# Seats dealt to partitions in snake order, and the loads and remainders of the last gate matrix put in another order

## The chip, the cores and the metric

The kernel runs on one core of a Trainium2 chip. The metric is the device time of one execution, in microseconds (us), as the median of several runs. The engines of the core work side by side, each through its own queue of instructions: PE (matmuls), DVE (vector), ACT (scalar), POOL (GpSimd) and SP, which here only issues transfers. The transfers are carried by 16 DMA engines. Each load that SP issues is cut into rows for all 16 of them, and is there when the last of the 16 has done its share.

## The reference

One decoder layer over 512 tokens of width 1024. The first half (projection, sparse attention, mLSTM, output projection, layer norm) is not touched by the change. What follows it is:

```python
    for i in range(DEPTH):
        ...
        g_sel = jnp.argmax(g_prob, axis=-1)
        ...
        top_w, top_i = lax.top_k(e_prob, TOP_K_EXPERTS)
        ...
        h = jax.nn.silu(jnp.einsum('nd,edf->nef', xt, e_gate[sl])) * jnp.einsum('nd,edf->nef', xt, e_up[sl])
        h = h * comb[:, g, :, None]
        y = y + jnp.einsum('nef,efd->nd', h, e_down[sl])
        ...
    x = _layer_norm(DEEPNORM_ALPHA * x + ffn, ln2_g, ln2_b)
    return x + jax.nn.sigmoid(x @ ple_gate_w) * (p_i @ ple_proj_w)
```

There are 32 experts. Each token takes two of them, so there are 1,024 pairs of token and expert. The reference's own router, on its own inputs, gives the experts between 103 and 6 tokens each: 103, 88, 71, 53, 49, 42, 40, 40, 38, 37, 34, 33, 33, 31, 29, 28, 28, 26, 25, 25, 23, 19, 18, 17, 17, 15, 14, 12, 11, 11, 8 and 6.

## The kernel before

**The expert stage** is a row of 41 items (`ITEM`). An item is one expert with 64 seats for its tokens, or a small item with 32 seats; nine experts have a second item for tokens 65 and on. For an item POOL gathers the tokens' rows of x1 (lines 819 and 824), PE turns them (line 2226), multiplies with the gate and up weights (line 2236, small items line 2252), turns the hidden values (lines 2284 and 2260) and multiplies with the down weights (line 2292, small items line 2269). ACT moves the outputs to `rows_x` (line 1110) and POOL scatters them into `pair_dram` (lines 837 and 830).

**Seats and partitions.** A token's place among its expert's tokens is its seat. The row `count_c` (line 774) holds 0 to 63 in order; a comparison with it gives the one-hot table `seat`, with which PE makes the row numbers for the indirect transfers. So the seat s sits in partition s, and the other half of its 4 KB row in partition 64 + s. In a small item a row is cut in four, and the quarters of seat s sit in partitions s, 32 + s, 64 + s and 96 + s. The rows of seats without a token are left out of the transfer by its bounds check.

**The expert weights** come in three pieces of 1 MB (q = 0, 1 for gate and up, q = 2 for down), 32 times three. Six rings of three buffers hold them; five experts (`F` in `PLACES`) are known beforehand and the other 27 (`LOADS`) wait for the sorted order of the experts. `BEHIND[n]` is the expert whose buffers n takes over. It is `None` for the first of `LOADS` only. The loop over `LOADS` (line 607) issues pieces 0 and 1 of an expert as the multiplications of the one before in the ring end, and piece 2 one turn later, after pieces 0 and 1 of the next expert.

**Behind the weights** SP issues `p_raw`, `proj_raw` (line 623) and quarters 0 and 1 of the gate matrix of the last step (line 626). It then waits for all scatters and issues the pair rows of token tile 0 (line 673), gate quarter 2 (line 675), the pair rows of tiles 1 to 3, and gate quarter 3 (line 676). Quarter 3 goes into the four buffers `x_got` for gathered tokens.

**The last stage** (`rest`) splits each gate quarter in two numbers: ACT rounds it (line 1118) and DVE takes the remainder (line 1797, `split_gate`). For each of four token tiles DVE adds the two expert outputs (line 1840), makes the norm (lines 1516 to 1535), and PE turns the tile in two halves of four blocks (line 2134). ACT copies the halves to `a_hi` (line 1157), DVE makes their low parts (line 1541), and PE multiplies with the four quarters (lines 1885 to 1887, 12 matmuls a quarter). The order on PE is turn(0), gate(0, 0), gate(0, 1), gate(0, 2), turn(1), gate(0, 3), gate(1, 0) and so on. Ahead of them PE makes the product of p and `ple_proj` (line 2145).

The queues are written out by hand; nothing is scheduled by a planner.

## Time and profile before

| | us |
|---|---|
| median of 3 runs | 651.04 (649.38 to 651.44) |
| the profiled execution | 649.64 |
| its span, first to last instruction | 647.9 |
| expert stage in it, PE from the first to the last item | 334.3 to 572.1 |
| last stage in it | 572.1 to 647.9 |

The span is 1.74 us shorter than the profiled execution's own time; that is what lies around it. Instants in this text are microseconds from the start of the span. A page of the profile gives the busy share in 40 slices; the views used below cut smaller windows out of the same execution.

### The profile page before, as it was taken

To read this page: it belongs to the slowest core of one execution; us is meant where nothing else is said; L and a number is where in the kernel's file an instruction comes from. 1 tells how busy PE (TensorE), PEld (TensorE's weight loads), DVE (VectorE), ACT (ScalarE), POOL (GpSimd) and SP (SyncE) were. 2 spreads that over 40 slices of the span, in tenths; PEclk is the share of its full clock that TensorE was granted. 3 is DMA by queue.
4 is the path that set the end of the run, shared out by engine and by line. 5 is a ranking of instruction groups with operands and counts; after the bars stand their busy time and mean duration, and the time that the engine had idled before them with its cause. 6 is when DMAs were issued, how large, how long until landed. Compare 5 with 4: busy or idle time off the path is not lost.

```text
span 647.9 us, 11767 instructions
## 1 busy us (share of the span) xinstructions
PE 607.1 (94%) x4589; PEld 441.4 (68%) x4589; DVE 360.0 (56%) x862; ACT 177.6 (27%) x351; POOL 167.1 (26%) x186
## 2 busy tenths in 40 slices
PE   8999999899999998999799999986699999979996
PEld 6868989687888877887665555554455555435885
DVE  6779999678978685859662112211111121129855
ACT  4673323334244243402101111110011111235221
POOL 2419181001010010521233333332234343110100
PEclk9999999899999998999999999997899999979999
DMA  7512433004003201097998999999999999957003
GB/s 244 213 53 66 178 109 136 1 33 180 1 2 103 110 2 64 30 380 290 402 370 319 416 414 417 418 415 419 415 419 416 417 416 418 403 198 322 1 2 133
DMA packets 30013, 151.33 MB, mean 234 GB/s; under 512 B 6588, under 2 KB 6868, under 8 KB 16000
## 3 DMA queue, kind: packets, MB, share of 16 engines
q1 hardware_dynamic: 24352, 142.10, 54.9%
q0 software_dynamic: 5600, 8.42, 3.5%
q8 instruction: 38, 0.62, 0.4%
q14 instruction: 23, 0.19, 0.1%
HBM read 146.67 MB, written 12.98 MB: 246 GB/s over the span
## 4 chain that ended last, share of the span: by engine, by line
PE 56%; DVE 12%; DMA 9%; issue 4%; ACT 1%; POOL 1%; SPq 1%; DVEq 0%; ACTq 0%
PE bank L2236 13%; PE bank L1885 7%; PE bank L1887 7%; PE bank L1886 7%; PE bank L2292 7%; DMA slots<-in_w_exp_dram 5%; DMA rows_x<-in_ple_gate_dram 4%; PE bank L2252 3%; PE bank L2226 2%; PE bank L2269 1%; PE bank L2008 1%; PE bank L1980 1%; DVE res L1359 1%; PE bank L1995 1%; PE bank L2186 1%
## 5 line engine op out<-in xcount | busy, mean ns | idle before, releaser
L1787 DVE COPY rows_x<-bank 128x128 f32<-128x128 f32 (+1 forms) x41 | 10.9, 267 | 181.0 <-PE bank L2284 103.3
L1885 PE MATMUL bank<-w_hi,a_hi 128*128 128x384 f32 (+1 forms) x240 | 88.8, 370 | 1.6 <-DVE a_lo L1541 1.6
L1887 PE MATMUL bank<-w_hi,a_lo 128*128 128x384 f32 (+1 forms) x240 | 87.1, 363 | 0.0
L1886 PE MATMUL bank<-w_lo,a_hi 128*128 128x384 f32 (+1 forms) x240 | 87.1, 363 | 0.0
L1885 PE MATMUL bank<-a_hi,w_hi 128*128 128x512 f32 (+1 forms) x176 | 68.8, 391 | 2.3 <-DVE a_lo L1541 1.5
L1886 PE MATMUL bank<-a_lo,w_hi 128*128 128x512 f32 (+1 forms) x176 | 66.9, 380 | 0.0
L1887 PE MATMUL bank<-a_hi,w_lo 128*128 128x512 f32 (+1 forms) x176 | 66.9, 380 | 0.0
L837 POOL DMA_INDIRECT pair_dram<-rows_x,row_put x26 | 26.4, 1015 | 103.1 <-ACT rows_x L1110 103.1
L1885 PEld LDWEIGHTS bank<-w_hi,a_hi 128*128 128x128 f32 x240 | 45.8, 191 | 7.1 <-DVE a_lo L1541 2.0
L2236 PE MATMUL bank<-raw,rows_x 128*64 128x256 f32 x416 | 47.7, 381 | 1.9 <-DMA raw<-in_w_exp_dram 1.4
L1887 PEld LDWEIGHTS bank<-w_hi,a_lo 128*128 128x128 f32 x240 | 45.5, 190 | 4.5
L1886 PEld LDWEIGHTS bank<-w_lo,a_hi 128*128 128x128 f32 x240 | 45.6, 190 | 4.3
L1110 ACT ACTIVATE rows_x<-bank 128x512 f32<-128x512 f32 (+1 forms) x41 | 21.3, 519 | 97.0 <-PE bank L2292 72.9
L2236 PEld LDWEIGHTS bank<-raw,rows_x 128*64 128x64 f32 x416 | 29.7, 137 | 21.9 <-issue 6.1
L1105 ACT ACTIVATE pa<-bank 128x128 f32<-128x128 f32 (+1 forms) x41 | 10.6, 259 | 114.9 <-PE bank L2236 92.7
L1885 PEld LDWEIGHTS bank<-a_hi,w_hi 128*128 128x128 f32 (+1 forms) x176 | 31.9, 181 | 12.5 <-issue 2.6
L714 POOL TENSOR_TENSOR w_lo<-raw,w_hi 128x1024 fp32r<-128x1024 f32 x12 | 29.6, 2472 | 27.9 <-ACT w_hi L895 27.9
L1887 PEld LDWEIGHTS bank<-a_hi,w_lo 128*128 128x128 f32 (+1 forms) x176 | 31.8, 181 | 6.6
L1886 PEld LDWEIGHTS bank<-a_lo,w_hi 128*128 128x128 f32 (+1 forms) x176 | 31.9, 181 | 5.7
L741 POOL TENSOR_TENSOR small<-small 128x4 f32<-128x4 f32 x4 | 4.4, 1103 | 112.7 <-DVE small L1402 112.7
L819 POOL DMA_INDIRECT y<-x_dram,row_got x26 | 26.8, 1031 | 25.4 <-DVE row_put L1706 17.8
L2292 PE MATMUL bank<-raw,rows_x 128*64 128x512 f32 x104 | 26.9, 641 | 6.0 <-issue 5.5
(302 smaller groups left out, 1114.0 us busy)
## 6 DMA issues: line engine op xcount, KB each, us to landing
raw<-in_w_exp_dram SPq DMA_DIRECT2D x45, 1024.0 KB, 21.3
slots<-in_w_exp_dram SPq DMA_DIRECT2D x24, 1024.0 KB, 23.5
pa<-in_w_exp_dram SPq DMA_DIRECT2D x21, 1024.0 KB, 19.0
raw<-in_w_in_dram SPq DMA_DIRECT2D x19, 512.0 KB, 3.7
raw<-in_w_wide_dram SPq DMA_DIRECT2D x4, 1536.0 KB, 7.1
raw<-in_w_out_dram SPq DMA_DIRECT2D x4, 1024.0 KB, 7.7
rows_x<-in_w_exp_dram SPq DMA_DIRECT2D x4, 1024.0 KB, 17.7
raw<-pair_dram SPq DMA_DIRECT2D x8, 512.0 KB, 8.7
```

Source lines behind the costliest of these rows:

```text
L714: g.tensor_tensor(ring(w_lo, i), raw[:, r * PW:(r + 1) * PW], ring(w_hi, i).bitcast(F32), ALU.subtract).then_inc(s_wlo, 1)
L819: g.indirect_dma_start(out=x_got[s], out_offset=None, in_=x1_halves, in_offset=bass.IndirectOffsetOnAxis(ap=row_got[:, c:c + 1], axis=0), ...
L837: g.indirect_dma_start(out=pair_halves, out_offset=bass.IndirectOffsetOnAxis(ap=row_put[:, c:c + 1], axis=0), in_=y_out[s], in_offset=None ...
L1110: a.activation(y_out[s][:, 0:width], bank[4 + s % 2][:, 0:width], ACT.Copy).then_inc(s_outa, 1)
L1787: v.tensor_copy(ht[:, 0:width], bank[1][:, 0:width]).then_inc(s_ht, 1)
L1885: t_.matmul(o, lh, rh, start=first, stop=False)
L1886: t_.matmul(o, lh, rl, start=False, stop=False)
L1887: return t_.matmul(o, ll, rh, start=False, stop=last)
L2226: mm = t_.transpose(bank[2 + s % 2][:, c * P:(c + 1) * P], x_got[s][:, c * P:(c + 1) * P], ident[:, :])
L2236: mm = t_.matmul(gu_bank[par][f * SEATS:(f + 1) * SEATS, 0:2 * P], xt[par][:, at_:at_ + SEATS], expert_rows(s, q)[:, c, f * 2 * P:(f + 1) ...
L2252: mm = t_.matmul(o, xt[par][:, at_:at_ + HALF], cols, start=q == 0 and c == 0, stop=q == 1 and c == 3)
L2292: mm = t_.matmul(bank[4 + par][half * SEATS:(half + 1) * SEATS, :], ht[:, f * SEATS:(f + 1) * SEATS], expert_rows(s, 2)[:, 2 * half + f, : ...
```

## The change

**Seats.** `count_c` is filled by two iotas instead of one. Within each half of 32 partitions, partition 4a + 2b + r now holds the seat a + 16b for r = 0 and 15 - a + 16b for r = 1, so the partitions 0, 1, 2, 3 hold the seats 0, 15, 16, 31, and partitions 4 to 7 the seats 1, 14, 17, 30. POOL has one more instruction, and the waits on its counter `s_rc` are one higher.

**First load.** Piece 2 of the first of `LOADS` is issued right behind its pieces 0 and 1. All others keep their turn.

**Gate quarter 3** is issued by SP once all tokens are turned (`s_xt`), ahead of the wait for the scatters and so ahead of all pair rows.

**Remainders.** DVE makes the remainder of quarter 2 behind the two low halves of tile 0, no longer ahead of the first sum of tile 1. The last step of tile 0's norm is made in two halves, and PE turns each half as it is there.

```diff
-                    if i:
-                        m = LOADS[i - 1]
-                        if BEHIND[m] is not None:
-                            sp.wait_ge(s_dn, LAST[BEHIND[m]] + 1)
-                        load(before, SLOT[m], 2)
+                    if BEHIND[n] is None:
+                        load(e, SLOT[n], 2)
+                    elif BEHIND[LOADS[i - 1]] is not None:
+                        sp.wait_ge(s_dn, LAST[BEHIND[LOADS[i - 1]]] + 1)
+                        load(before, SLOT[LOADS[i - 1]], 2)
...
+            sp.wait_ge(s_xt, ITEMS)
+            sp.dma_start(gate_raw[3], d["ple_gate"][3, :, :]).then_inc(s_quarter[3], 16)
             sp.wait_ge(s_gu, 2 * ITEMS)
             sp.wait_ge(s_dn, ITEMS)
...
                     sp.dma_start(gate_raw[2], d["ple_gate"][2, :, :]).then_inc(s_quarter[2], 16)
-            sp.dma_start(gate_raw[3], d["ple_gate"][3, :, :]).then_inc(s_quarter[3], 16)
...
-            g.iota(count_c, pattern=[[1, SEATS]], base=0, channel_multiplier=0, **flags).then_inc(s_rc, 1)
+            dealt = count_c.rearrange("p (h a b r) -> p r h a b", h=2, a=8, b=2)
+            g.iota(dealt[:, 0], pattern=[[HALF, 2], [1, 8], [16, 2]], base=0, channel_multiplier=0, **flags)\
+                .then_inc(s_rc, 1)
+            g.iota(dealt[:, 1], pattern=[[HALF, 2], [-1, 8], [16, 2]], base=15, channel_multiplier=0, **flags)\
+                .then_inc(s_rc, 1)
...
+            def norm_scale_halves():
+                dve.wait_ge(s_ln2, 1)
+                dve.wait_ge(s_rs2, 1)
+                for c in (slice(0, 512), slice(512, DM)):
+                    v.scalar_tensor_tensor(out=mine[:, 0, c], in0=mine[:, 0, c], scalar=rs8[:, 0:1], in1=ln_b[:, c],
+                                           op0=ALU.mult, op1=ALU.add).then_inc(s_ln2, 1)
...
+                    if t == 1:
+                        split_gate(2)
                     expert_sum(t, 1)
...
-                    norm_scale(t, s_ln2, s_rs2)
                     if t == 0:
-                        split_gate(2)
+                        norm_scale_halves()
+                    else:
+                        dve.wait_ge(s_ln2, 2 * t + 2)
+                        norm_scale(t, s_ln2, s_rs2)
                     if t == 1:
                         split_gate(3)
...
-                        pe.wait_ge(s_ln2, 2 * t + 2)
-                        turn_tile(t, turned_2, s_x2t, s_x2lo)
+                        if t:
+                            pe.wait_ge(s_ln2, 2 * t + 3)
+                            turn_tile(t, turned_2, s_x2t, s_x2lo)
+                        else:
+                            for half in range(2):
+                                pe.wait_ge(s_ln2, 2 + half)
+                                for k in range(4):
+                                    mm = t_.transpose(turned_2[half][:, k * P:(k + 1) * P],
+                                                      mine[:, 0, (4 * half + k) * P:(4 * half + k + 1) * P], ident[:, :])
+                                mm.then_inc(s_x2t, 1)
```

The queue of SP at the first of `LOADS`, before. Line 607 reads an expert's number, the `ISA` rows are register work, and `pa` is the ring of the sixth buffer:

```order
L573 DMA pa<-in_w_exp_dram 128x2048
L573 ISA
L573 DMA pa<-in_w_exp_dram 128x2048
L607 TENSOR_LOAD order
L607 ISA x2
L573 ISA
L573 DMA raw<-in_w_exp_dram 128x2048
L573 ISA
L573 DMA raw<-in_w_exp_dram 128x2048
L573 ISA
L573 DMA pa<-in_w_exp_dram 128x2048
```

And the same place in the changed kernel:

```order
L573 DMA pa<-in_w_exp_dram 128x2048
L573 ISA
L573 DMA pa<-in_w_exp_dram 128x2048
L573 ISA
L573 DMA pa<-in_w_exp_dram 128x2048
L607 TENSOR_LOAD order
L607 ISA x2
L573 ISA
L573 DMA raw<-in_w_exp_dram 128x2048
L573 ISA
L573 DMA raw<-in_w_exp_dram 128x2048
```

The third load of `pa` has moved ahead of two loads of `raw` that wait for PE.

The queue of DVE in the last stage, from the remainders of quarters 0 and 1 to the second sum of tile 1, before:

```order
L1797 TENSOR_TENSOR w_lo<-rows_x,w_hi 128x2048 x2
L1840 SCALAR_TENSOR_TENSOR res<-raw,small,res 128x1024 x2
L1516 BN_STATS small<-res 128x6 x2
L1522 BN_AGGR small<-small 128x2
L1524 TENSOR_SCALAR small<-small 128x1
L1528 SCALAR_TENSOR_TENSOR res<-res,small,pa 128x1024
L1535 SCALAR_TENSOR_TENSOR res<-res,small,pa 128x1024
L1797 TENSOR_TENSOR w_lo<-y,w_hi 128x2048
L1840 SCALAR_TENSOR_TENSOR res<-raw,small,res 128x1024
L1541 TENSOR_TENSOR a_lo<-bank0,a_hi 128x4x128
L1541 TENSOR_TENSOR a_lo<-bank1,a_hi 128x4x128
L1840 SCALAR_TENSOR_TENSOR res<-raw,small,res 128x1024
```

And now, with the line numbers of the changed kernel:

```order
L1809 TENSOR_TENSOR w_lo<-rows_x,w_hi 128x2048 x2
L1852 SCALAR_TENSOR_TENSOR res<-raw,small,res 128x1024 x2
L1521 BN_STATS small<-res 128x6 x2
L1527 BN_AGGR small<-small 128x2
L1529 TENSOR_SCALAR small<-small 128x1
L1533 SCALAR_TENSOR_TENSOR res<-res,small,pa 128x1024
L1804 SCALAR_TENSOR_TENSOR res<-res,small,pa 128x512 x2
L1852 SCALAR_TENSOR_TENSOR res<-raw,small,res 128x1024
L1546 TENSOR_TENSOR a_lo<-bank0,a_hi 128x4x128
L1546 TENSOR_TENSOR a_lo<-bank1,a_hi 128x4x128
L1809 TENSOR_TENSOR w_lo<-y,w_hi 128x2048
L1852 SCALAR_TENSOR_TENSOR res<-raw,small,res 128x1024
```

The remainder with `y` as its source has moved behind three instructions, and one instruction over 1024 columns is now two over 512.

The queue of SP behind the expert weights, before:

```order
L673 DMA raw<-pair_dram 128x1024 x2
L675 DMA y<-in_ple_gate_dram 128x2048
L673 DMA raw<-pair_dram 128x1024 x6
L676 DMA y<-in_ple_gate_dram 128x2048
L680 DMA out_dram<-pa 128x512 x8
```

And now:

```order
L667 DMA y<-in_ple_gate_dram 128x2048
L675 DMA raw<-pair_dram 128x1024 x2
L677 DMA y<-in_ple_gate_dram 128x2048
L675 DMA raw<-pair_dram 128x1024 x6
L681 DMA out_dram<-pa 128x512 x8
```

The load of quarter 3 has moved from behind the pair rows to their front.

## Rows read from the trace of the kernel before

**Rows 1.** The page: span, then the chain that ended last by line.

```profile
span 647.9 us, 11767 instructions
...
PE bank L2236 13%; PE bank L1885 7%; PE bank L1887 7%; PE bank L1886 7%; PE bank L2292 7%; DMA slots<-in_w_exp_dram 5%; DMA rows_x<-in_ple_gate_dram 4%; PE bank L2252 3%; PE bank L2226 2%; PE bank L2269 1%; PE bank L2008 1%; PE bank L1980 1%; DVE res L1359 1%; PE bank L1995 1%; PE bank L2186 1%
```

**Rows 2.** The chain that ended last, 540 to 606: start, us, what.

```profile
551.59 28.72 DMA rows_x<-in_ple_gate_dram
580.33 1.92 ACT w_hi L1118
```

**Rows 3.** Busy time by window; the last two numbers are DMA share and GB/s.

```profile
350.00:560.00 210.00, 195.73 (x2131) 114.09 (x2127) 39.10 (x112) 29.90 (x75) 71.59 (x71) 0.97 1.02 417
561.00:579.00 18.00, 13.36 (x174) 7.08 (x163) 1.35 (x6) 3.77 (x8) 3.56 (x4) 0.86 0.58 238
339.00:345.00 6.00, 5.84 (x51) 3.52 (x49) 1.23 (x5) 0.56 (x2) 1.73 (x2) 1.00 0.59 193
```

**Rows 4.** DMA share (tenths) and GB/s, 540 to 600 in slices of 1.5 us.

```profile
DMA  9999999999999988888654331038999999999100
GB/s 421 426 410 415 410 418 426 415 426 426 415 431 396 440 374 374 369 371 325 268 213 183 137 134 77 36 87 358 385 393 393 421 418 421 423 431 404 76 0 0
```

**Rows 5.** Page: queue of indirect transfers: packets, MB, share of 16 engines.

```profile
q0 software_dynamic: 5600, 8.42, 3.5%
```

**Rows 6.** Order of time, SP's queue: start, us, line, transfer.

```profile
332.45 0.91 SPq L573 DMA_DIRECT2D pa<-in_w_exp_dram  x2
342.16 2.05 SPq L573 DMA_DIRECT2D raw<-in_w_exp_dram  x2
344.39 4.30 SPq L573 DMA_DIRECT2D pa<-in_w_exp_dram  x3
350.92 0.33 SPq L573 DMA_DIRECT2D raw<-in_w_exp_dram  x1
...
357.96 2.06 SPq L573 DMA_DIRECT2D raw<-in_w_exp_dram  x2
...
578.93 0.81 SPq L673 DMA_DIRECT2D raw<-pair_dram  x2
```

**Rows 7.** Order of time, PE: start, us, line, count, idle time before it.

```profile
442.63 3.68 PE L2292 MATMUL bank<-raw,rows_x 128*64 128x512 f32 x8 [5.49 <-issue]
...
571.00 1.07 PE L2269 MATMUL bank<-raw,rows_x 128*32 128x256 f32 x16 [1.12 <-DVE rows_x L1787]
575.00 1.22 PE L2145 MATMUL bank<-pa 128*128 128x512 f32 x1 [2.92 <-DMA pa<-in_ple_proj_dram]
```

**Rows 8.** Order of time, POOL: the wait in the first half, and the last scatter.

```profile
285.84 1.52 POOL L803 TENSOR_TENSOR small<-small 128x1 f32<-128x1 f32 x1 [7.97 <-DVE small L1524]
...
573.28 0.98 POOL L830 DMA_INDIRECT pair_dram<-rows_x,row_put  x1 [1.47 <-ACT rows_x L1110]
```

**Rows 9.** Order of time, DVE in the last stage.

```profile
582.28 2.29 DVE L1797 TENSOR_TENSOR w_lo<-rows_x,w_hi 128x2048 fp32r<-128x2048 f32 x1 [0.32 <-ACT w_hi L1118]
584.49 2.68 DVE L1840 SCALAR_TENSOR_TENSOR res<-raw,small,res 128x1024 f32<-128x1024 f32 x2
...
591.84 2.28 DVE L1797 TENSOR_TENSOR w_lo<-y,w_hi 128x2048 fp32r<-128x2048 f32 x1
...
602.38 2.28 DVE L1797 TENSOR_TENSOR last_lo<-y,last_hi 128x2048 fp32r<-128x2048 f32 x1
```

**Rows 10.** Order of time, PE and ACT in the last stage.

```profile
592.17 1.03 PE L2134 MATMUL bank<-ident,res 128*128 128x128 f32 x8
592.96 1.41 PE L2186 MATMUL bank<-w_hi 128*128 128x512 f32 x5
595.98 0.50 PE L1885 MATMUL bank<-w_hi,a_hi 128*128 128x512 f32 x1 [1.61 <-DVE a_lo L1541]
...
604.32 1.04 PE L2134 MATMUL bank<-ident,res 128*128 128x128 f32 x8
...
592.87 1.09 ACT L1157 ACTIVATE a_hi<-bank 128x512 fp32r<-128x512 f32 x2 [0.36 <-PE bank L2134]
```

More of the change, by code:

```diff
@@ L790, in _ @@
             g.memset(quarter_row, -4.0).then_inc(s_rc, 1)
-            pool.wait_ge(s_rc, 15 + FIX)
+            pool.wait_ge(s_rc, 16 + FIX)
             for q in (1, 2, 3):
@@ L794, in _ @@
                                 pattern=[[0, 1]], channel_multiplier=-1).then_inc(s_rc, 1)
-                pool.wait_ge(s_rc, 15 + FIX + q)
+                pool.wait_ge(s_rc, 16 + FIX + q)
             g.affine_select(out=half_row, in_=half_row, compare_op=ALU.is_gt, fill=-1.0, base=SEATS, pattern=[[0, 1]],
@@ L809, in _ @@
             g.memset(y_flat[:, 0:GW], 0.0).then_inc(s_rc, 1)
-            pool.wait_ge(s_rc, 21 + FIX)
+            pool.wait_ge(s_rc, 22 + FIX)
             x1_halves = x1_dram.rearrange("t (h c) -> (t h) c", h=2)
@@ L1612, in _ @@
             dve.wait_ge(s_rb, 16)
-            dve.wait_ge(s_rc, 20 + FIX)
+            dve.wait_ge(s_rc, 21 + FIX)
             step(v.tensor_tensor(logit, bank[0][:, 0:NT * 36].rearrange("p (t c) -> p t c", t=NT),
@@ L2192, in places @@
                 pe.wait_ge(s_cho, 1)
-                pe.wait_ge(s_rc, 20 + FIX)
+                pe.wait_ge(s_rc, 21 + FIX)
                 for t in range(NT):
```

## The prediction, made before the changed kernel was run

> **What bounds the kernel now.** I read the chain of waits first. Between 551.59 and 580.33 it is a transfer: a load of the gate matrix is issued, and ACT can round it only 28.7 us later [rows 2]. A load of 1 MB at 417 GB/s [rows 3] takes 2.5 us, so this one stood behind some ten others. PE leads the chain by line [rows 1], but the busy time by window says what sets its pace: from 350 to 560 the 16 DMA engines are busy throughout (a full window reads 1.02), while PE is idle for 210 - 195.7 = 14.3 us [rows 3]. One of those waits is the 5.49 us ahead of the down product at 442.63 [rows 7]. In the expert stage and up to the gate quarters the transfers are the bound.
>
> The slices from 540 on show how the queue ends [rows 4]. The share does not drop at once. It goes down in steps from about 561 to 579, and over these 18 us it is 0.58 [rows 3]. Engines run out of work one after another, and a load counts only when the last of its 16 shares has landed. Every 1 MB load gives each engine the same eight rows of 8 KB. What can be uneven is the indirect traffic, 8.42 MB [rows 5], since empty seats are always the high ones.
>
> Behind 580.33 the path is ACT's rounding (1.92), DVE's remainder of quarter 1 and the two sums from 584.49 [rows 2, 9], the norm, PE's turn at 592.17, and from 595.98 on PE, nearly without a gap [rows 10].
>
> **The seats.** The snake gives each group of four neighbouring partitions one seat out of each run 0 to 7, 8 to 15, 16 to 23 and 24 to 31. If the work were even, what was done from 561 to 579, 18 x 0.58 = 10.4 us of share, would take 10.4 / 1.02 = 10.2 us and end at 571.2 instead of about 579: 7.8 us earlier. From below: zero, if seats have nothing to do with it. From above: 8.7 us, if the landing at 580.33, 1.3 us behind the last busy slice, moves with the mean of the engines and not with the slowest. A second way to the number is a count over the 41 items with the tokens per expert. Suppose engine e of eight serves partitions 4e to 4e + 3 and the same 32 further on, and eight more engines do so for the upper 64. Then the fullest engine has 752 KB both ways, the emptiest 288 KB, the mean 512 KB. At 417 / 16 = 26.1 GB/s that is 29.5, 11.3 and 20.1 us: a spread of 18.2 us, where the slices show 18. After the snake the same count gives 20.4 at most and 19.8 at least. I take 7.8 less 0.5 for unevenness from elsewhere that the trace can't separate: **7.3 us**.
>
> The Trainium skill, "DMA: Bandwidth & Descriptors", section on the descriptor swizzle, has engines served by just such groups, engine = 8 * (partition >> 6) + ((partition >> 2) & 7), for a direct transfer of 1 MB. By it the gain would be the count's 29.5 - 20.4 = 9.1 us and the time 639.0; no row here shows which engine took which row. The same page says that DMA engines 7 and 15 are usually slower than the others, which would speak for a smaller gain; the rows can't tell it.
>
> **Piece 2 of the first load.** From 339 to 345 the share is 0.59 [rows 3]: 6 x (0.98 - 0.59) = 2.3 us are unused, because SP has sent two loads at 332.45 and waits for PE until 342.16; piece 2 goes at 344.39 [rows 6]. Now it goes at 333.4 and fills 2.5 us of the gap. That pays only if the queue doesn't run dry later. The next long pause of SP is from 350.92 to 357.96. Six loads are sent from 342.16 to 351 [rows 6], 6 x 2.5 = 15.0 us from about 344, so up to 359 and, with the items' rows, to some 361; a load sent at 357.96 moves data about 2 us later, as the one of 342.16 does. With one load less the queue ends at about 358.6 to 359.8, against 359.9. So 1.0 to 2.3 us, and I take **2.0 us**, as the indirect rows fill the rest. The third load passes two loads that wait for PE, and delays neither.
>
> **PE in the expert stage.** The transfers end 9.3 us earlier; PE must follow. It has 14.3 us of idle time up to 560, [rows 3], and between 560 and 575 it waits for weights again [rows 7]. So it can, and the last weights stay the bound of its last down product at 571.00.
>
> **Quarter 3 in front.** It is sent when the last tokens are turned, about 9 us ahead of the last down product, and lies directly behind quarter 1 in the queue. Quarter 1 lands at 580.3 - 9.3 = 571.0, quarter 3 at 573.5. The last scatter was issued at 573.28 and the pair rows at 578.93, 5.65 us later [rows 6, 8]; now at 564.0 and 569.6. They queue behind quarter 3: 512 KB each, 1.25 us, so at 574.8 and 576.0. DVE is ready for the first sum at 584.49 - 9.3 = 575.2 and for the second at 576.5. The load costs nothing, with 0.4 us to spare. Without that cover it would cost up to its 2.5 us. Quarter 2, sent behind the first pair, lands near 578.5; its remainder started at 591.84 behind a rounding of 1.9 us [rows 2, 9], so it is wanted by 580.6 at the earliest.
>
> **The remainder of quarter 2.** It takes 2.28 us between the norm (591.9) and the sum of tile 1 [rows 9]. Moved, the two low halves come 2.2 us earlier for DVE. But ACT has its two copies ready only at 593.4 and 593.96 [rows 10], and PE has its five idle products up to 594.37. With the first half turned 0.6 us earlier, gate(0, 0) starts at 594.3 and not at 595.98: 1.6 us. Most of it is lost again. DVE works without pause up to the remainder of quarter 3, which ends at 602.38 + 2.28 = 604.66 [rows 9]; its work is the same in another order, plus 0.1 us for two instructions in place of one and some 0.2 us of waiting for ACT's copies, for which the moved remainder was the cover. So it ends at 605.0. PE would turn tile 1 at 602.7 and then wait for it; gate(0, 3) started at 604.32 + 1.04 = 605.36. **0.3 us** are left, between -0.5 (if ACT's copies come later than here) and 0.7 (605.36 - 604.66). From there PE is the bound, and no wait of DVE lies on the path.
>
> **The second iota** costs POOL some 0.2 us near 273, ahead of an idle time of 7.97 us [rows 8]: nothing.
>
> **The sum.** 7.3 + 2.0 + 0.3 = 9.6 us. The profiled execution goes from 649.64 to 640.0, its span from 647.9 to 638.3. The four executions known (649.38, 649.64, 651.04, 651.44) have the mean 650.4, 0.6 under the median of the three; from it I get **640.8 us**.
>
> **Rivals.** (1) *The steps of the dry-out come from the engines, not from the seats.* For it: nothing in the rows ties an engine to a seat. Against: the count's 18.2 us. Then 2.3 us are left: 648.1. Chance 0.12. (2) *The engines take the rows in another grouping*, for instance eight neighbouring partitions, so that the snake evens out only within each 32. By the count the spread before would be 32 us, which speaks against it, and the snake would take 5.8 us off the fullest engine; for a grouping in between I take half of my term, 3.7 us, and get 644.4. Chance 0.15. (3) *All terms at their upper ends*: 8.7 + 2.3 + 0.7 and PE's product of p at the full clock (the granted clock was 0.86 from 561 to 579 [rows 3]), as it no longer stands still before it: 638.0 or a little less. Chance 0.11. (4) *Slower: quarter 3 stands in front of the pair rows with nothing to cover it.* If seats and the early load bring nothing, the queue is busy up to 579 as now, quarter 3 lands 2.5 us behind quarter 1, and the pair rows behind it. It decides from the point where the first pair rows land later than 584.49; they then land up to 2.5 us later than now, and DVE's order gives back nothing: 1.6 us more, 652.0. Chance 0.05. The forecast keeps 0.57.
>
> **How the numbers follow.** About 0.3% (2 us) is what a measurement of this kernel can tell from no change. The likeliest case has its own range from 638.3 (9.1 for the seats and 0.7 for the order) to 643.5 (unevenness of 2 us left, 1.0 for the early load). The range for 8 in 10 goes on to rival 2 and to most of rival 3, and up to rival 1: 637.0 to 648.3. Rivals 1 and 4 and the edges between them make up the chances of no change and of slower: 0.06 and 0.05.
>
> **What would show it.** In the profile after: the share from 550 on falls within 2 or 3 us instead of 18; the gate load's issue to landing is some 20 us, not 28.7; the hole at 339 to 345 is filled; PE's 5.49 us at 442 is gone or short; the first sum stands near 575.2; DVE's remainder of quarter 3 is waited for by PE. It would be wrong if the share still falls in steps over more than 10 us, if the hole comes back near 358, or if the first sum waits for `pair_dram`.

## The result: 3.4 us by the medians, 5.4 us in one pair of profiles from the first gather on, 9.6 were forecast

The changed kernel takes 646.29 us (median of 14 runs, 643.25 to 647.53). In the same comparison the kernel before takes 649.73 us (14 runs, 648.41 to 654.17). The ratio is 0.9935, its 95% interval 0.992 to 0.9951. So the medians are 3.4 us apart, and the ratio puts the gain at 4.2 us, between 3.2 and 5.2; the forecast of 640.8 us lies 5.5 us under the measured time, though that time is inside the range given.

The profiled execution of the changed kernel has a span of 645.3 us (before 647.9 [rows 1]) and a time of 647.05. Its indirect transfers still move 8.42 MB in 5600 packets.

**Two points to count from.** The spans differ by 2.6 us only, but the first half of the program blurs that number. The first gather of the expert stage is the first DMA_INDIRECT of POOL in it. Here it is in the trace of before and then of after (start, us, line, transfer, idle time ahead):

```profile
329.38 1.26 POOL L819 DMA_INDIRECT y<-x_dram,row_got  x1 [17.81 <-DVE row_put L1706]
```

```profile
332.19 1.26 POOL L824 DMA_INDIRECT y<-x_dram,row_got  x1 [17.78 <-DVE row_put L1711]
```

The first half of the two programs is the same but for a small iota that POOL makes in an idle time, and yet the changed kernel is 2.8 us late at 332.19. Over the thirteen profiled executions of this study this instant lies anywhere from 328.4 to 333.5. Of the 2.8 us, 2.0 are there in the first ten microseconds: ACT's rounding of the second block of `xT` waits for its load. Before, then after:

```profile
6.87 1.06 ACT L1026 ACTIVATE a_hi<-res 128x1024 fp32r<-128x1024 f32 x1 [0.78 <-DMA res<-in_xT_dram]
```

```profile
8.83 1.06 ACT L1031 ACTIVATE a_hi<-res 128x1024 fp32r<-128x1024 f32 x1 [2.77 <-DMA res<-in_xT_dram]
```

In the thirteen traces this rounding starts between 6.4 and 8.8, and the four in which it starts before 7.0 (before, all but the seats, the late piece, and the second run of the seats and the early piece) have the four earliest first gathers. Two of these four have the new seats, so the new seats alone don't make the first half late.

From here on every instant is therefore also given **counted from the first gather of its own trace**, written as +us. From there the end is at 647.9 - 329.4 = +318.5 before and at 645.3 - 332.2 = +313.1 after: 5.4 us gained. This is one pair of traces. A second profile of the changed kernel, below, ends at +312.3. The 5.4 lies a little outside the interval of the ratio, so it serves to find where time went, and not as the size of the gain.

**Where they come from.** ACT's rounding of gate quarters 0 and 1 after (the second of them answers to the 580.33 of [rows 2]):

```profile
574.44 1.91 ACT L1123 ACTIVATE w_hi<-rows_x 128x2048 fp32r<-128x2048 f32 x1 [4.07 <-DMA rows_x<-in_ple_gate_dram]
576.95 1.91 ACT L1123 ACTIVATE w_hi<-rows_x 128x2048 fp32r<-128x2048 f32 x1 [0.60 <-DMA rows_x<-in_ple_gate_dram]
```

Quarter 1 has landed at 576.95 - 332.19 = +244.8, before at 580.33 - 329.38 = +251.0. That is 6.2 us, where 9.3 were forecast. The share of the DMA engines in tenths and the GB/s from 540 on, in slices of 1.5 us as in [rows 4]:

```profile
DMA  9999999999999999999999965788999999810000
GB/s 407 437 396 408 425 415 437 421 426 432 415 407 418 431 426 424 423 391 415 419 433 426 413 271 213 257 213 202 393 423 410 418 415 423 322 74 0 0 0 0
```

The long slope is gone: no slice under 391 GB/s up to 574.5, then a fall within 3 us. Behind it quarter 3 and, from their issue at 576.87 on, the pair rows are under way. In the window 561 to 579 the share is 0.92 and no longer 0.58 [rows 3]. The rows behind it, on DVE, on the chain and in SP's queue:

```profile
581.29 1.29 DVE L1852 SCALAR_TENSOR_TENSOR res<-raw,small,res 128x1024 f32<-128x1024 f32 x1
583.78 1.28 DVE L1852 SCALAR_TENSOR_TENSOR res<-raw,small,res 128x1024 f32<-128x1024 f32 x1 [1.20 <-DMA raw<-pair_dram]
```

```profile
571.14 5.60 DMA pair_dram<-rows_x,row_put
...
577.25 6.51 DMA raw<-pair_dram
583.78 1.30 DVE res L1852
```

```profile
561.59 0.34 SPq L667 DMA_DIRECT2D y<-in_ple_gate_dram  x1
576.87 1.26 SPq L675 DMA_DIRECT2D raw<-pair_dram  x2
```

In this trace the chain no longer runs over the gate quarters. It goes through the last scatter and the pair rows, and DVE waits 1.20 us for the second of them: a new wait, behind quarter 3. The first sum is at +249.1 (581.29) against +255.1 (584.49 [rows 9]), so 6.0 us early, and the second at +251.6 against +256.5, only 4.9 early. In the last stage PE turns tiles 0 and 1 at

```profile
589.44 1.23 PE L2402 MATMUL bank<-ident,res 128*128 128x128 f32 x8 [3.01 <-DVE res L1804]
...
600.67 1.06 PE L2150 MATMUL bank<-ident,res 128*128 128x128 f32 x8 [0.39 <-DVE res L1540]
602.78 0.50 PE L1901 MATMUL bank<-last_hi,a_hi 128*128 128x512 f32 x1 [1.05 <-DVE last_lo L1809]
```

which is +257.3 and +268.5, against +262.8 and +274.9 (592.17 and 604.32 [rows 10]). 5.5 and 6.4 us early; of the 6.4 gate(0, 3), PE's products with quarter 3 for tile 0, gives a part back at once, since it waits 1.05 us for the remainder of quarter 3. At the end 5.4 are left.

**What holds the last scatter.** It was issued at +243.9 before (573.28 [rows 8]) and at +239.0 after (571.14): 4.9 us, and not 9.3. PE is why. Here is its busy time from the end of its last long wait for weights (3.15 us before, 4.32 after) to the end of the last down product, before and then after (after the time, PE comes first; the last two numbers are DMA share and GB/s):

```profile
468.63:572.07 103.44, 99.96 (x1129) 56.62 (x1129) 17.50 (x54) 16.88 (x41) 33.56 (x33) 0.99 0.99 407
467.65:569.92 102.27, 100.62 (x1129) 56.69 (x1129) 17.52 (x54) 16.88 (x41) 33.02 (x33) 0.98 1.02 417
```

Of the 3.5 us that PE stood idle before, 1.65 are left, all of them short waits for DVE to hand over the hidden values; it waits for no weights any more. PE leaves its last long wait 3.8 us earlier (+135.5 in place of +139.2) and needs 1.2 us less from there, which but for rounding makes the 4.9. Behind the scatter stand its landing and the pair rows.

### The profile page after: what moved, and what is told of

It reads as the page before. It is cut to its first block and busy times, and to the rows that moved or that the text cites. A ratio compares the mean times of both kernels' runs of the same rounds, so it can differ in the third digit from the quotient of the medians.

```text
span 645.3 us, 11769 instructions
## 1 busy us (share of the span) xinstructions
PE 603.5 (94%) x4589; PEld 439.8 (68%) x4589; DVE 360.6 (56%) x863; ACT 177.4 (27%) x351; POOL 167.8 (26%) x187
## 3 DMA queue, kind: packets, MB, share of 16 engines
q0 software_dynamic: 5600, 8.42, 3.6%
## 5 line engine op out<-in xcount | busy, mean ns | idle before, releaser
L2252 PEld LDWEIGHTS bank<-raw,rows_x 128*64 128x64 f32 x416 | 30.0, 138 | 20.4 <-issue 5.8
L824 POOL DMA_INDIRECT y<-x_dram,row_got x26 | 26.8, 1031 | 25.4 <-DVE row_put L1711 17.8
```

The lines of the kernel that those rows point to most:

```text
L824: g.indirect_dma_start(out=x_got[s], out_offset=None, in_=x1_halves, in_offset=bass.IndirectOffsetOnAxis(ap=row_got[:, c:c + 1], axis=0), ...
L2252: mm = t_.matmul(gu_bank[par][f * SEATS:(f + 1) * SEATS, 0:2 * P], xt[par][:, at_:at_ + SEATS], expert_rows(s, q)[:, c, f * 2 * P:(f + 1) ...
```

## The experiments

All medians below are set against runs of the kernel before taken beside them on the same chip. The noise of the first half is in the medians as well; a difference of under 1.5 us between two variants is not told apart by them, and there the traces are read from the first gather.

### The seats alone, and all but the seats

The kernel before with the two iotas, nothing else:

```diff
-            g.iota(count_c, pattern=[[1, SEATS]], base=0, ...)
+            dealt = count_c.rearrange("p (h a b r) -> p r h a b", h=2, a=8, b=2)
+            g.iota(dealt[:, 0], pattern=[[HALF, 2], [1, 8], [16, 2]], base=0, ...)
+            g.iota(dealt[:, 1], pattern=[[HALF, 2], [-1, 8], [16, 2]], base=15, ...)
```

> The kernel before with the snake order of seats alone. Theory A (the seats make nearly all of the gain, the early load none, the order on DVE about 0.5 us, quarter 3 in front costs about 1 us): 5 to 6 us under the kernel before, ratio about 0.992, DMA share still falling by steps but over some 5 us. Theory B (the seats give less than they seem, the early load gives its 2 us): 2 to 3 us under, ratio 0.996.

Measured: 644.77 us against 650.32, ratio 0.992 (0.9894 to 0.9947). And the changed kernel with the one iota of before:

> The changed kernel with seats 0 to 63 in order again. Theory A: within 0.5 us of the kernel before (quarter 3 in front of the pair rows against the order on DVE), the dry-out again over 18 us. Theory B: 2 to 3 us under the kernel before.

Measured: 648.77 us against 650.32, ratio 0.9981 (0.9961 to 1.0001). The DMA slices from 540 on, of the seats alone:

```profile
DMA  9999999999999999999999762069999999999200
GB/s 424 429 400 428 399 414 436 421 410 426 437 410 404 430 427 418 434 404 404 426 418 422 307 256 113 1 186 328 382 344 374 401 415 426 418 445 388 87 0 0
```

With the seats alone the queue is full up to 573 and empty at 577.5. And of all but the seats:

```profile
DMA  9999999999999989998765433149999999930000
GB/s 418 426 413 404 425 409 426 429 423 421 415 415 426 410 369 380 399 426 328 322 254 213 180 142 145 79 142 363 393 418 401 410 421 418 418 145 16 0 0 0
```

Here the fall is the old one, in steps from about 567 to 579, as in [rows 4]. The landing of quarter 1, in the seats alone and in all but the seats:

```profile
578.23 1.91 ACT L1122 ACTIVATE w_hi<-rows_x 128x2048 fp32r<-128x2048 f32 x1 [0.76 <-DMA rows_x<-in_ple_gate_dram]
```

```profile
579.90 1.91 ACT L1119 ACTIVATE w_hi<-rows_x 128x2048 fp32r<-128x2048 f32 x1 [0.70 <-DMA rows_x<-in_ple_gate_dram]
```

Their first gathers are at 333.48 and 328.92: +244.7 and +251.0. The seats alone give the whole of the 6.2 us, everything else together gives nothing there. All ten profiles with the new seats (without the other deal of the next section) have quarter 1 landed between +244.2 and +245.4, with a mean of +244.8, and both profiles with the old ones at +251.0. From the first gather to the end the seats alone take 6.3 us off, the rest 0.5; together, in the changed kernel, they take off 5.4 in one profile and 6.2 in another, so the rest adds nothing to the seats. This settles rival 1: the steps of the dry-out come from the seats. It also names the miss. The fall still takes some 4.5 us, in the view of the seats alone:

```profile
573.00:577.50 4.50, 4.18 (x10) 2.01 (x11) 0.00 (x0) 1.91 (x1) 0.92 (x1) 1.00 0.55 225
```

The prediction's own arithmetic makes 4.5 x (1.02 - 0.55) / 1.02 = 2.1 us of unevenness of that, and 7.8 less the 6.2 measured makes 1.6, where 0.5 was allowed. Where this remainder comes from is open: the count over the items leaves 0.6 us between the engines.

Even with quarter 3 behind the pair rows, as here, the landing of quarter 1 isn't alone on the path any more. The chain of the seats alone:

```profile
572.94 5.43 DMA pair_dram<-rows_x,row_put
578.51 3.88 DMA raw<-pair_dram
```

The pair rows have landed at 582.39, and DVE, which comes from quarter 1, starts the first sum at 582.41. The two paths meet there, and a still earlier landing of quarter 1 would have moved nothing. In other profiles with quarter 3 behind, the chain takes the one path or the other.

That a part of the gain is there long before the end is seen at PE's wait for weights in the middle of the stage, before at 442.63 [rows 7]. In the seats alone it ends at 444.88, in all but the seats at 442.12, and in after at

```profile
443.11 3.68 PE L2308 MATMUL bank<-raw,rows_x 128*64 128x512 f32 x8 [5.25 <-issue]
```

From the first gather these are +113.3 before, +110.9 after, +111.4 with the seats alone and +113.2 without them. Some 2 of the 6.2 us are there at that point, nearly all of the seats' making. The wait itself stays at 5.2 to 5.5 us: PE moves forward with its weights.

### Another deal, to test which partitions share an engine

Within each half of 32 the seats are dealt so that groups of eight neighbouring partitions get equal work and groups of four don't: of eight partitions the first four get seats from 0 to 15, the other four from 16 to 31.

```diff
-            dealt = count_c.rearrange("p (h a b r) -> p r h a b", h=2, a=8, b=2)
+            dealt = count_c.rearrange("p (h a w b r) -> p w b r h a", h=2, a=4, w=2, b=2)
...
```

(with eight iotas of base 16w + 8b + 7r and step 1 or -1 for the eight values of w, b and r)

> The changed kernel with another order of seats: groups of eight neighbouring partitions get one seat out of each run 0 to 3, 4 to 7 and so on, but within the eight the first four hold the seats of 0 to 15 and the next four those of 16 to 31. Theory A (an engine serves four neighbouring partitions and the same four 32 further on): counted over the items, half of the engines carry 25.3 us of indirect rows and half 14.8 us, so the DMA share falls in two steps some 10 to 13 us apart, and gate quarter 1 lands about 5 us later than in the changed kernel. Rival (an engine serves eight neighbouring partitions): 29.4 and 10.8 us, 19 us between the steps, and quarter 1 lands 9 us later.

Measured: one run of 650.30 us beside runs of before of 650.41, and this trace:

```profile
DMA  9999999999999999999976654437999999992000
GB/s 412 425 413 411 422 406 421 431 418 423 421 412 434 410 429 415 429 415 431 369 332 280 251 219 203 174 137 270 380 382 385 393 399 418 423 418 120 0 0 0
```

```profile
331.98 1.26 POOL L825 DMA_INDIRECT y<-x_dram,row_got  x1 [19.33 <-DVE row_put L1712]
```

```profile
580.86 1.91 ACT L1124 ACTIVATE w_hi<-rows_x 128x2048 fp32r<-128x2048 f32 x1 [0.62 <-DMA rows_x<-in_ple_gate_dram]
```

The slope is back, over 12 us from 568.5 to 580.5, and quarter 1 lands at +248.9, 4.1 us behind the changed kernel. The count over the items by groups of four partitions says 25.4 us for the fullest engine against 20.4, so 5.0 later. By groups of eight this deal is no worse than the other: the same count gives 29 us for the fullest engine here and 30 in the changed kernel, so quarter 1 would not have landed later at all. (The 9 us later that the expectation gives its rival compares the count by eights with the changed kernel's by fours, and is wrong.) So the engines do take groups of four neighbouring partitions, and rival 2 falls. There is one run and one profile of this deal, but its +248.9 lies 3.5 us outside all ten with the other one. The Trainium skill's "DMA: Bandwidth & Descriptors", in "The descriptor swizzle", gives just these groups for a direct transfer; by this run's 4.1 us the groups of four hold for gathers and scatters that leave rows out, too.

### Piece 2 of the first load at its old turn, and with the seats alone

The changed kernel with the old block of six lines in the loop over `LOADS`:

```diff
-                    if BEHIND[n] is None:
-                        load(e, SLOT[n], 2)
-                    elif BEHIND[LOADS[i - 1]] is not None:
-                        sp.wait_ge(s_dn, LAST[BEHIND[LOADS[i - 1]]] + 1)
-                        load(before, SLOT[LOADS[i - 1]], 2)
+                    if i:
+                        m = LOADS[i - 1]
+                        if BEHIND[m] is not None:
+                            sp.wait_ge(s_dn, LAST[BEHIND[m]] + 1)
+                        load(before, SLOT[m], 2)
```

> The changed kernel with piece 2 of the first load at its old turn. Theory A: same time as the changed kernel within 0.3 us, although the hole at the start of the expert stage is back: the changed kernel loses the 2.3 us again when SP pauses for PE and the queue runs low. Theory B: 2 us slower than the changed kernel.

Measured: 645.45 us against 650.32, ratio 0.993 (0.9905 to 0.9955); the changed kernel had 646.29 and later 645.78. Quarter 1 has landed at +245.1, after +244.8. The end of this profile is at +314.7, though, 1.6 us behind the changed kernel's; that loss arises behind quarter 1, at the pair rows, and is taken up in the next section. And the other way round, the kernel before with the two iotas and the early piece, no other change:

> The snake order of seats and the early load alone. Against e1: the hole at the start of the expert stage is filled, the queue runs low 7 and 20 us later, and quarter 1 lands at most 0.5 us earlier counted from the first gather; time equal within the measurement. Rival: 2 us faster than e1.

Measured: 644.57 us against 650.41, ratio 0.9903 (0.9878 to 0.9928); end at +311.7, with the seats alone +312.2. The same kernel once more, last of the experiments, ends at +312.7. The landing of quarter 1 says it best, since all that the piece can give must pass there: in the seven profiles with the new seats and the early piece its mean is +244.8, and in the three with the new seats and the late piece it is +244.8 too. So the early piece is worth 0 within some 0.5 us, not 2.0. Its effect on the transfers is seen when the same 30 us are cut out of both traces in windows of 6 us, the first at +10. The last two numbers of a row are the DMA share and GB/s. Before:

```profile
339.40:345.40 6.00, 5.84 (x49) 3.38 (x47) 1.13 (x4) 0.56 (x2) 1.33 (x2) 1.00 0.59 193
345.40:351.40 6.00, 6.00 (x91) 3.42 (x87) 1.11 (x3) 1.42 (x3) 2.06 (x2) 1.00 0.98 354
351.40:357.40 6.00, 6.00 (x66) 3.77 (x64) 1.11 (x3) 0.66 (x2) 2.30 (x3) 1.00 1.02 423
357.40:363.40 6.00, 6.00 (x47) 3.30 (x45) 1.18 (x3) 0.88 (x2) 1.79 (x2) 1.00 1.02 409
363.40:369.40 6.00, 5.83 (x83) 3.30 (x82) 0.84 (x3) 0.88 (x2) 2.04 (x2) 1.00 1.02 420
```

After:

```profile
342.20:348.20 6.00, 5.92 (x51) 3.38 (x47) 1.20 (x4) 0.56 (x2) 1.36 (x2) 1.00 0.97 352
348.20:354.20 6.00, 6.00 (x91) 3.45 (x89) 1.11 (x3) 1.40 (x3) 2.06 (x2) 1.00 0.98 347
354.20:360.20 6.00, 6.00 (x66) 3.77 (x62) 1.11 (x3) 0.68 (x3) 2.27 (x3) 1.00 0.99 397
360.20:366.20 6.00, 6.00 (x47) 3.31 (x45) 1.18 (x3) 0.88 (x2) 1.83 (x2) 1.00 0.98 330
366.20:372.20 6.00, 5.84 (x80) 3.27 (x79) 0.84 (x3) 0.88 (x2) 2.04 (x2) 1.00 0.98 379
```

The hole is filled: 352 GB/s where there were 193. But the later windows give it back, 330 and 379 where there were 409 and 420. The five rows add up to (193 + 354 + 423 + 409 + 420) x 6 us = 10.8 MB before and (352 + 347 + 397 + 330 + 379) x 6 us = 10.8 MB after. The work on PE is the same in each window, and SP's loads into buffers that PE sets free start at the same instants: +12.8 for the first two in both, +21.5 before and +21.6 after for the three sent last. SP's queue shows the same total: ten weight loads of 1 MB up to +31 in both, in groups of 2, 2, 3 and 3 before [rows 6] and of 3, 2, 2 and 3 after:

```profile
335.24 1.42 SPq L573 DMA_DIRECT2D pa<-in_w_exp_dram  x3
344.99 2.05 SPq L573 DMA_DIRECT2D raw<-in_w_exp_dram  x2
350.32 1.20 SPq L573 DMA_DIRECT2D pa<-in_w_exp_dram  x2
353.75 9.09 SPq L573 DMA_DIRECT2D raw<-in_w_exp_dram  x3
```

Before and after differ in the seats too, but the seats don't make this pattern. Where both have them, the same windows read 180, 371, 424, 409 and 422 GB/s with the seats alone and 354, 347, 405, 344 and 381 with the early piece: 10.8 and 11.0 MB, a difference of 0.4 us at the full rate.

A load sent earlier fills a hole only by taking from the queue what it would have worked on later. The hole did not come back as a hole near 358, which the prediction named as the sign to look for; it came back as a lower rate at a share that still reads 0.98. Why the engines read busy at 330 GB/s was not tried.

### Quarter 3 behind the pair rows again

The changed kernel with SP's load of quarter 3 where it was before:

```diff
-            sp.wait_ge(s_xt, ITEMS)
-            sp.dma_start(gate_raw[3], d["ple_gate"][3, :, :]).then_inc(s_quarter[3], 16)
             sp.wait_ge(s_gu, 2 * ITEMS)
...
                     sp.dma_start(gate_raw[2], d["ple_gate"][2, :, :]).then_inc(s_quarter[2], 16)
+            sp.dma_start(gate_raw[3], d["ple_gate"][3, :, :]).then_inc(s_quarter[3], 16)
```

> The changed kernel with gate quarter 3 sent behind all pair rows as in the kernel before. Theory A: the second sum no longer waits for pair rows, 0.5 to 1.2 us faster than the changed kernel. Theory C (the pair rows are late because of the last scatter's landing alone, and quarter 3 has landed by then): no difference.

Measured: 644.27 us against 650.32, ratio 0.9919 (0.989 to 0.9949). DVE has both sums in one piece, with no wait:

```profile
579.62 2.67 DVE L1851 SCALAR_TENSOR_TENSOR res<-raw,small,res 128x1024 f32<-128x1024 f32 x2
```

With its first gather at 330.39 the sums are at +249.2 and +250.6, and the end at +312.3, 0.8 us ahead of the changed kernel. The same kernel and the changed one were run once more beside each other:

> The changed kernel itself, beside the next two on one chip. 0.9935 of the kernel before in its first measurement; counted from the first gather its profile is 5.4 us under that of before. If the first half of the kernel is only late by chance in some executions, the offset of the first gather differs from profile to profile without relation to the change, and the ratio here lies between 0.991 and 0.994.

> The changed kernel with quarter 3 behind the pair rows again (e4): same time as e10 within 0.5 us, 0.8 us faster than the changed kernel.

Measured: 645.78 us for the changed kernel (ratio 0.9917, 0.9885 to 0.9949) and 643.75 with quarter 3 behind (0.9899, 0.9875 to 0.9923), both against 650.45. The medians again lie 2 us apart, but the intervals overlap, and this time the traces don't show the loss: the changed kernel's two sums stand together,

```profile
581.19 2.68 DVE L1852 SCALAR_TENSOR_TENSOR res<-raw,small,res 128x1024 f32<-128x1024 f32 x2
```

and its end is at +312.3 against +312.1. So this pair doesn't bear out the 0.8 us that the expectation repeats. The kernel with the late piece, which has quarter 3 in front as well, waits more:

```profile
580.65 2.68 DVE L1852 SCALAR_TENSOR_TENSOR res<-raw,small,res 128x1024 f32<-128x1024 f32 x2 [1.88 <-DMA raw<-pair_dram]
```

It ends at +314.7, against +311.9 for the same kernel with quarter 3 behind (the next section). Of these 2.8 us, 1.2 are there when the last scatter is issued (+240.7 against +239.5), another 1.3 until the pair rows are issued: from the scatter to the issue of the pair rows it takes 6.7 us here, and 5.4 to 5.7 in the seven profiles with the new seats and quarter 3 behind. How much of that is quarter 3's doing one profile can't say.

So of three profiles with the new seats and quarter 3 in front two have a sum that waits 1.2 to 1.9 us for `pair_dram`, and one has none. Of the seven with it behind five have no wait, and two wait 0.17 and 0.47 us. Quarter 3 in front of the pair rows goes with an end that is 0.2, 0.8 and 2.8 us later in the three pairs of profiles; by the medians its cost is not told apart from zero. No profile shows a gain from it, and PE starts on quarter 3 last of all.

### DVE's order alone

The kernel of the last section (quarter 3 behind) with the first piece at its old turn too; what is left of the change are the seats and the order on DVE and PE.

> The snake order of seats and the new order of DVE and PE in the last stage, without the early load and with quarter 3 behind. Against e1: gate(0, 0) starts 1.5 us earlier behind the second sum, and the end 0.3 to 0.5 us earlier, since gate(0, 3) waits for DVE. Rival: the whole 1.5 us stays.

Measured: 645.2 us against 650.41, ratio 0.9921 (0.99 to 0.9943). From the first gather (331.87) the end is at +311.9, against +312.2 with the seats alone. That is the 0.3 us forecast, but it isn't clear of the noise. From the start of the first sum to the end, the four profiles with the old order take 63.1 to 63.4 us, and seven with the new one, in which the second sum doesn't wait by itself, take 62.9 to 63.5. The mechanism does show. From the first sum to gate(0, 0), PE's first product of the stage, it is 9.4 us in place of 11.5, so 2.1 us earlier (1.5 expected). It is lost again: from turn to turn tile 0 has 11.2 us (12.1 before) and tile 1 has 13.2 (11.9 before), the difference being the wait for the remainder of quarter 3 that the row at 602.78 of after shows.

### The remainder on POOL

If DVE's remainders set the pace of tiles 0 and 1, POOL, idle there, could make the one of quarter 2.

```diff
+                    if t == 0:
+                        pool.wait_ge(s_ghi, 3)
+                        g.tensor_tensor(gate_lo[2], gate_raw[2], gate_hi[2].bitcast(F32), ALU.subtract)\
+                            .then_inc(s_ylo, 1)
...
-                    if t == 1:
-                        split_gate(2)
```

> The changed kernel with quarter 3 behind the pair rows and the remainder of quarter 2 made by POOL, behind its first inverse root, in place of DVE. If DVE's unbroken row of work up to the remainder of quarter 3 is what takes the gain of the moved remainder back, gate(0, 3) now follows the turn of tile 1 at once, and the kernel is 1 to 1.7 us faster than e4. Rival (DVE is slowed by POOL's work beside it, or the norm of tile 1 is late anyway): no faster than e4.

Measured: 648.24 us against 650.41, ratio 0.9963 (0.9946 to 0.998), and against the same kernel without this step (quarter 3 behind) 3.9 us later from the first gather to the end. POOL's row, then DVE's and PE's:

```profile
586.96 4.48 POOL L889 TENSOR_TENSOR w_lo<-y,w_hi 128x2048 fp32r<-128x2048 f32 x1
```

```profile
587.07 5.59 DVE L1807 SCALAR_TENSOR_TENSOR res<-res,small,pa 128x512 f32<-128x512 f32 x2 [0.53 <-POOL small L807]
```

```profile
592.14 1.94 PE L2403 MATMUL bank<-ident,res 128*128 128x128 f32 x8 [5.95 <-DVE res L1807]
```

The expected gain of 1 to 1.7 us doesn't come; the expectation's rival, DVE slowed by POOL, does. The two halves of the norm's last step take 5.59 us in place of 1.41, and the view of that line alone shows how they share it (ns, min/median/max):

```profile
L1807 DVE SCALAR_TENSOR_TENSOR res<-res,small,pa x2: 741/2832/4923, 587.1 to 591.9; 128x512 f32<-128x512 f32 x2
```

The first half takes 4,923 ns (the second starts at 591.9), the second 741 ns. The first starts 0.1 us behind POOL's instruction and ends at 592.0, 0.6 us behind POOL's end at 591.4.

### The seats and the early piece, once more

> Seats and early load again (e8). If quarter 3 in front of the pair rows costs 1 us and the order on DVE and PE gives 0.3 us, it is 0.7 us faster than the changed kernel, counted from the first gather 311.7 against 313.1 us; the medians should differ by 0.5 to 1.5 us. Rival: e8 was a lucky set of runs and the two have the same time.

Measured: 643.03 us against 650.45, ratio 0.9896 (0.987 to 0.9922), end at +312.7, where the changed kernel beside it has +312.3. The six measurements of kernels with the seats and with quarter 3 behind (the two of this section, two of the changed kernel with quarter 3 behind, the seats alone, and DVE's order) have medians from 643.03 to 645.2 and ends from +311.7 to +312.7. The best to keep is one of them; which one the runs don't tell. The two with the seats and the early piece alone have the lowest ratios, 0.9903 and 0.9896, against 0.9935 and 0.9917 of the changed kernel. In the head-to-head of this last comparison the difference is 645.78 - 643.03 = 2.75 us, with intervals that overlap and traces that say 0.3 us the other way. The rival, that the two have the same time, isn't excluded.

## Why the prediction was wrong

In short: 9.6 us were forecast and 3.4 to 5.4 came. The prediction put the early piece at 2.0 us where it gives nothing clear of the noise, the seats at 7.3 us where they give 6.2, and it let the last scatter move with the transfers by 9.3 us where PE let it move by 4.9, which used up the cover for quarter 3 in front of the pair rows.

**What bounds the kernel: right for most of the stage, wrong for its end.** The transfers set the pace of the first part, and PE's idle times moved with the weights. "PE must follow. So it can, and the last weights stay the bound of its last down product" failed. The 14.3 us of idle time up to 560 lie mostly ahead of 468.63; behind it there were 3.5, and with the new seats PE is the bound from there on, with no wait for weights. That the 5.49 us at 442 would be gone or short was wrong too: it is 5.25, since both ends of the wait moved. And the gate loads' issue to landing, forecast at some 20 us, has a median of 26.7 (28.6 before), as SP sends them earlier too.

**The seats: mechanism right, term mis-sized.** 7.3 us were forecast, 6.2 came (+251.0 to +244.8, the same in the changed kernel and with the seats alone). The step was "7.8 less 0.5 for unevenness": about 1.6 are left, and the fall over 4.5 us in the seats' trace shows 2.1. The count's own upper end, 9.1 us, was further off. The Trainium skill, "DMA: Bandwidth & Descriptors", section "The descriptor swizzle", gives the groups for which that count was made; the grouping holds here, and the 9.1 us don't.

**Piece 2: wrong.** 2.0 us were forecast, nothing clear of the noise came. The step that failed is the sum of six loads that kept the queue busy to 358.6. It treated the queue as full at the rate of 417 GB/s as soon as it isn't empty. The windows of before already had 354 GB/s in the 6 us behind the hole, at a share of 0.98. The lower bound of 1.0 should have been 0: all but the first three loads of these 30 us are set by the buffers that PE sets free, and piece 2 doesn't change their number.

**Quarter 3 in front: wrong by its margin.** "Costs nothing, with 0.4 us to spare" moved the last scatter and the landing of quarter 1 by the same 9.3 us. They did not move alike. The last scatter went by 4.9 us, to where PE's own work allows it, and quarter 1 went by 6.2. So DVE, which follows quarter 1, was ready 1.1 us sooner after the issue of the pair rows than before: 581.29 - 576.87 = 4.4 us against 584.49 - 578.93 = 5.6 us [rows 6, 9]. That is more than the margin of 0.4. With the seats alone, and quarter 3 behind, the pair rows already land just as DVE is ready. In the changed kernel's trace the price is 1.2 us on the second sum, in another of its executions nothing, and with the late piece 1.9. This is rival 4 in small, without its condition: it does not need that the seats bring nothing.

**The order: right in its mechanism, its size not resolved.** 0.3 was forecast, and one pair of profiles gives 0.3 (+312.2 to +311.9), which is less than two profiles of one kernel differ by. The place where the gain is lost, the remainder of quarter 3, was named.

**The sum.** Forecast 9.6, found 5.4 in the profile: 4.2 are missing. The terms of the miss are 1.1 for the seats, 2.0 for piece 2 and 1.2 for the pair rows, 4.3 together; that they fit so well is partly luck, as each is known to some 0.5 us only. The other 1.3 of the 5.5 us between forecast and median aren't tied to a step. The start of the expert stage varies by 5 us between executions of the same first half, and the base of 650.4 us came from four runs.

**Rivals.** The seats alone against all but the seats settle rival 1, and the other deal settles rival 2. Rival 3 asked for all upper ends and got none. Its one right part is PE's product of p, which takes 14.00 us instead of 16.87; the granted clock in the window 561 to 579 is 1.00 and no longer 0.86 [rows 3]. The reason given, that PE no longer stands still before it, isn't borne out: PE idles 2.04 us before it (2.92 before), in the second profile of the changed kernel 2.84 with the same 14.00, and with the seats and the early piece 1.42 with 15.70. It does not lie on the path: DVE's sums wait for the pair rows.

**Signs.** The hole filled, the steps gone and PE's wait for the remainder of quarter 3 came as named. The fall takes 4.5 us with the seats alone, not 2 or 3, and the first sum is 6.0 us early, not 9.3. A sign of being wrong, a sum that waits for `pair_dram`, came for the second sum.

## What to carry to other kernels

When the DMA share falls off in steps and the loads that follow wait for the slowest engine, look at which partitions the indirect transfers really use, and deal the rows over groups of four; this one edit carried all that could be measured. Then ask what else reaches the same point: here the last scatter and its pair rows, held by PE's own work, let the first sum come some 6 us earlier and no more. A load sent earlier gains only if more bytes can be asked for in the whole stretch: count the buffers that come free and not the hole. And keep out of the front of a queue whatever is wanted last, since a margin of 0.4 us is less than what two executions of one kernel differ by (the two profiles of the changed kernel end 0.8 us apart, counted from the first gather).

## What the runs showed of the hardware beyond what was expected

**A GpSimd instruction holds up DVE.** Besides the run with the remainder on POOL, the trace of before has the same in its first half. A DVE instruction on 4 columns, which takes 0.16 us elsewhere in that trace, takes 3.40 us beside a POOL one of 4.64 us, and both end at 266.16 or 266.17:

```profile
261.52 4.64 POOL L767 TENSOR_TENSOR w_lo<-raw,w_hi 128x2048 fp32r<-128x2048 f32 x1 [18.06 <-ACT w_hi L1004]
```

```profile
262.77 3.40 DVE L1386 SCALAR_TENSOR_TENSOR small<-pa 128x4 f32<-128x4 f32 x1
```

The Trainium skill, "SBUF — State Buffer", section "Who interferes with whom", says that a VectorE instruction with two inputs in SBUF contends with a GpSimd instruction that reads SBUF. Its section "Summary: rules for kernel authors" adds that the second of the two to issue fully blocks until the first finishes. The traces agree: DVE starts second both times, takes 4,923 ns in place of 741, and ends 0.6 us and 0.01 us behind POOL.

**The DMA share does not show a lower rate.** It reads 0.98 at 330 GB/s and 1.02 at 409 to 423 GB/s, in windows of the same length in which PE does the same work. Where the share is near one, the GB/s beside it must be read too.

**A first half that isn't touched moves by 5 us.** The first gather lies between 328.4 and 333.5 us in thirteen profiles. Instants far down a trace are best compared from a landmark near the change.
